# Hybrid streaming encoder layer on one core: the down projection as seven products instead of eight

## Chip, cores and metric

One Trainium2 chip, one NeuronCore. The metric is the device time of one execution in microseconds, as the median of several runs. TensorE is called PE below, VectorE DVE, ScalarE ACT, GpSimd POOL and SyncE SP.

## The reference

One layer of a streaming encoder over T = 576 tokens (512 of a prompt and 64 of a second request group that share the weights), width 1024, everything fp32. After forgetting attention, latent attention and a cross attention into 256 memory tokens come the SwiGLU feed-forward with hidden width 2816 and a last RMSNorm. The part that is changed:

```python
hf = rms_norm(x, g_ffn)
x = x + (jax.nn.silu(hf @ w_gate) * (hf @ w_up)) @ w_down
...
y = rms_norm(x, g_final)
```

The down projection multiplies a (576 x 2816) matrix by a (2816 x 1024) one.

## The kernel before

Everything is kept turned: features on the 128 partitions, tokens along the free axis (576, in two halves `x_low` and `x_high` of HT = 288). A matrix element is kept as two fp32r numbers, `hi` (a rounding, written by ACT) and `lo` (the rest, `src - hi`, written by DVE or POOL), and each product of two 128x128 and 128x288 blocks is three matmuls: hi x hi, lo-weight x hi and hi-weight x lo (`product`, lines 499 to 501).

**Front** (until about 421 us): projections, the attentions and the cross attention. The change leaves it alone.

**Gate and up** are one product of the 576 tokens with 22 pairs of a gate and an up tile. The first two pairs are done plainly; the other NW = 20 pairs go by a scheme with seven block products in place of eight (`seven`, called once per pair, 84 matmuls of 288 columns): the 2x2 blocks are (gate, up) x (features 0-511, 512-1023) for the weights and (features) x (token halves) for the input. Sums of input blocks (`tf`, then `th`/`tl`) are made once. Sums of weight blocks are made for each pair by DVE (`weight_sums`, lines 2071 to 2076) into the SBUF tile `ss` (one of them in PSUM); ACT writes the `hi` parts (`op_high`), POOL the `lo` parts of the three unsummed blocks (`op_low`, line 2395) and DVE those of the four sums (`op_rest`, line 2081). Each of the seven products has a PSUM area of its own (`W_BANK`), and DVE adds them up (lines 2116 to 2144), scales with `rstd`, lets ACT apply SiLU and writes the hidden tile `hidf[:, t, :]` (line 2154). The order of work on each engine is written out by hand; a Fori loop covers two pairs per turn.

**Down** (`down_part`): eight output tiles m of 128 features; for each, 22 hidden tiles t x two token halves x three matmuls, 132 matmuls of 288 columns, into two PSUM banks. Weights come in three pieces per output tile (8, 8 and 6 hidden tiles: `DOWN_K`); ACT and POOL split each (`down_part` on ACT, line 2409 on POOL). The hidden tiles are split once, `hidhi`/`hhi`/`hlo` by ACT (`hid_high`) and `hidlo` by DVE (`hid_rest`, line 2139). The first two output tiles are taken together while the hidden tiles are still being split. Per output tile DVE scales the sum with `rstd` (line 2189), adds it into the residual `xb` (line 2191) and adds up the squares that ACT makes for the last norm (line 2197).

**End**: the last output tile is done in two parts of 348 and 228 tokens, so that the norm of the first part (sums over the partitions as small matmuls with `ones`, line 1078; a square root on ACT; a reciprocal on DVE; transposes that spread it, line 1087) runs beside the matmuls of the second. DVE multiplies `xb` (which ACT has already multiplied with the gains) with the norm (line 2218), and SP stores `y`.

## Time and profile before

| | us |
|---|---|
| median of 3 runs (815.74 to 816.13) | 815.87 |
| span of the profiled execution, first to last instruction | 814.9 |
| PE busy in the span | 798.7 |
| DVE, ACT, POOL busy | 540.7, 408.9, 348.8 |

The profiled execution's own time is its span and the start and end of the program around it; the median lies 1.0 us above the span. Busy time is the time in which at least one instruction of the engine ran. A matmul's row lasts about twice as long as its share, since matmuls overlap each other; what one costs is read from the distance of starts. PE has 5842 matmuls, DMA moves 75.9 MB at a mean of 93 GB/s.

### The profile page before, as it was taken

What the parts mean: (1) busy time and instruction counts of PE and PEld (TensorE: products, weight loads), DVE (VectorE), ACT (ScalarE), POOL (GpSimd) and SP (SyncE); (2) the same over time, 40 slices, a digit from 0 to 9 for tenths busy, and PEclk for the clock granted to TensorE, in tenths of its full rate; (3) what the DMA queues carried; (4) which work ended last, traced back from release to release, by engine and by line L of the source; (5) the groups of instructions that cost most, each with busy time, mean ns of one, the idle gap of its engine ahead of it and who ended that gap; (6) DMA issues with size and microseconds to landing.
All of it is one profiled execution on the core that took longest, in us unless ns stands there. A gap on an engine that the chain in (4) does not pass through costs nothing.

```text
span 814.9 us, 15967 instructions
## 1 busy us (share of the span) xinstructions
PE 798.7 (98%) x5842; PEld 761.1 (93%) x5842; DVE 540.7 (66%) x970; ACT 408.9 (50%) x753; POOL 348.8 (43%) x258
## 2 busy tenths in 40 slices
PE   6999999999999999999999999999999999999996
PEld 6987998888888999998999999999999999999996
DVE  5445467887769637467599989998889985212213
ACT  7461565666677225455474555455554564322221
POOL 3655863383214546640654333333323336543420
PEclk9999999999999999999999999999999999999998
DMA  7443432110025234330133322223322232323103
GB/s 246 121 129 99 152 100 68 35 47 27 27 82 217 78 105 130 104 109 23 52 104 105 105 91 68 98 103 103 103 77 77 103 117 75 114 74 95 46 2 116
DMA packets 26518, 75.90 MB, mean 93 GB/s; under 512 B 2896, under 2 KB 7448, under 8 KB 26328
## 3 DMA queue, kind: packets, MB, share of 16 engines
q1 hardware_dynamic: 25904, 74.28, 28.4%
q10 hardware_dynamic: 560, 0.88, 0.3%
q8 instruction: 36, 0.59, 0.3%
q14 instruction: 18, 0.15, 0.1%
HBM read 68.62 MB, written 6.53 MB: 92 GB/s over the span
## 4 chain that ended last, share of the span: by engine, by line
PE 91%; DVE 3%; ACT 2%; issue 2%; DMA 1%; POOL 1%; SPq 0%; DVEq 0%; ACTq 0%
PE ps L499 28%; PE ps L500 27%; PE ps L501 27%; PE ps L658 2%; PE ps L676 2%; PE ps L517 1%; PE ps L928 1%; DMA wraw<-w_front 1%; POOL wlo L2244 1%; PE ps L525 1%; DVE xb L2218 1%; PE ps L641 1%; PE ps L913 1%; PE ps L640 1%; DVE probs L1774 0%
## 5 line engine op out<-in xcount | busy, mean ns | idle before, releaser
L499 PE MATMUL ps<-hhi,whi 128*128 128x288 f32 (+1 forms) x896 | 267.4, 298 | 6.7 <-DVE hlo L1613 5.8
L500 PE MATMUL ps<-hhi,wlo 128*128 128x288 f32 (+1 forms) x896 | 265.4, 296 | 0.0
L501 PE MATMUL ps<-hlo,whi 128*128 128x288 f32 x800 | 237.0, 296 | 0.0
L1123 ACT ACTIVATE whi<-wraw 128x1024 fp32r<-128x1024 f32 (+3 forms) x138 | 114.9, 838 | 136.2 <-PE ps L501 122.3
L499 PEld LDWEIGHTS ps<-hhi,whi 128*128 128x128 f32 x896 | 169.5, 189 | 8.5 <-DVE hlo L1613 5.7
L500 PEld LDWEIGHTS ps<-hhi,wlo 128*128 128x128 f32 x896 | 169.1, 189 | 0.2
L501 PEld LDWEIGHTS ps<-hlo,whi 128*128 128x128 f32 x800 | 150.9, 189 | 0.0
L2395 POOL TENSOR_TENSOR wlo<-wraw,whi 128x512 fp32r<-128x512 f32 x60 | 78.6, 1323 | 146.8 <-ACT whi L1123 146.8
L2244 POOL TENSOR_TENSOR wlo<-wraw,whi 128x256 fp32r<-128x256 f32 (+2 forms) x83 | 89.9, 1111 | 85.6 <-ACT whi L1123 85.4
L501 PE MATMUL ps<-hidlo,whi 128*128 128x288 f32 (+2 forms) x352 | 104.0, 296 | 0.0
L2409 POOL TENSOR_TENSOR wlo<-wraw,whi 128x1024 fp32r<-128x1024 f32 (+1 forms) x24 | 59.3, 2478 | 72.9 <-ACT whi L1123 72.9
L501 PE MATMUL ps<-tl,whi 128*128 128x288 f32 x240 | 71.4, 297 | 0.0
L500 PE MATMUL ps<-th,wlo 128*128 128x288 f32 x240 | 71.3, 297 | 0.0
L499 PE MATMUL ps<-th,whi 128*128 128x288 f32 x240 | 70.9, 295 | 0.0
L1123 ACT ACTIVATE whi<-ss 128x512 fp32r<-128x512 f32 x61 | 38.3, 631 | 63.8 <-PE ps L501 35.4
L501 PEld LDWEIGHTS ps<-hidlo,whi 128*128 128x128 f32 x352 | 66.2, 188 | 0.0
L2189 DVE TENSOR_TENSOR tmp<-ps,rstd 128x576 f32<-128x576 f32 (+2 forms) x9 | 6.2, 690 | 87.1 <-PE ps L501 87.1
L499 PE MATMUL ps<-hidhi,whi 128*128 128x288 f32 (+2 forms) x192 | 56.9, 297 | 0.0
L500 PE MATMUL ps<-hidhi,wlo 128*128 128x288 f32 (+2 forms) x192 | 56.9, 296 | 0.0
L1123 ACT ACTIVATE probs<-probs,small 128x128 f32<-128x128 f32 (+4 forms) x72 | 40.1, 557 | 32.8 <-DVE small L1774 32.4
L499 PEld LDWEIGHTS ps<-th,whi 128*128 128x128 f32 x240 | 45.2, 188 | 0.0
L500 PEld LDWEIGHTS ps<-th,wlo 128*128 128x128 f32 x240 | 45.2, 188 | 0.0
(292 smaller groups left out, 1806.7 us busy)
## 6 DMA issues: line engine op xcount, KB each, us to landing
wraw<-w_ff SPq DMA_DIRECT2D x44, 512.0 KB, 4.2
wraw<-w_front SPq DMA_DIRECT2D x41, 512.0 KB, 3.6
wraw<-w_down SPq DMA_DIRECT2D x16, 512.0 KB, 3.6
wraw<-w_down SPq DMA_DIRECT2D x8, 384.0 KB, 3.2
wraw<-w_front SPq DMA_DIRECT2D x7, 384.0 KB, 3.6
xa<-x_t SPq DMA_DIRECT2D x8, 288.0 KB, 5.0
xs<-x_t SPq DMA_DIRECT2D x7, 288.0 KB, 6.5
out_fox_k<-kt SPq DMA_DIRECT2D x4, 288.0 KB, 2.6
```

Source lines behind the costliest of these rows:

```text
L499: nc.tensor.matmul(out, lh, rh, start=start, stop=False)
L500: nc.tensor.matmul(out, ll, rh, start=False, stop=False)
L501: return nc.tensor.matmul(out, lh, rl, start=False, stop=stop)
L517: mm = nc.tensor.matmul(ps[:, bank, at + tt:at + tt + 1], source[:, 128 * tt:128 * tt + 128], ones[:, 0:1], start=True, stop=True)
L525: mm = nc.tensor.transpose(out[:, at:at + n], col[0:n, tt:tt + 1].to_broadcast([n, 128]), ident[0:n, 0:n])
L640: nc.tensor.matmul(out, q1[r][:, q], k1[r][:, ks], start=True, stop=False)
L658: mm = nc.tensor.transpose(ps[:, 2 + s % 2, 128 * kb:128 * kb + 128], probs[:, P_AT[u] + 128 * kb:P_AT[u] + 128 * kb + 128], ident[:, :])
L676: mm = nc.tensor.matmul(ps[64 * e:64 * e + 64, 4, 128 * kb:512], va[:, g, kb, h + e, :], pt[e][:, 512 * kb:512 * kb + 512 - 128 * kb], sta ...
L1123: return nc.scalar.activation(out, src, func, **kw)
L2244: mm = g.tensor_tensor(wlo[:, b % 3, c], wraw[:, b % 2, c], f(whi[:, b % 3, c]), ALU.subtract)
L2395: g.tensor_tensor(w_operand(1, j), src, f(w_operand(0, j)), ALU.subtract).then_inc(g_lo, 1)
L2409: g.tensor_tensor(ffw(n, 1, 1, w)[:, 0, :], (wraw2, wraw)[n % 4 // 2][:, n % 2, 0:w], f(ffw(n, 0, 1, w)[:, 0, :]), ALU.subtract).then_inc( ...
```

## The change

The down projection also goes by seven products. Output features are taken in 4 pairs of tiles, hidden features in three groups c (8, 8 and 6 tiles, halved: `D_KN` = 4, 4, 3), so there are ND = 12 steps s = 4c + pair, each with seven products j of 4 x 3 matmuls (3 x 3 in the last group), 12 x 7 x 3 x (4, 4, 3) = 924 matmuls in place of 1056. For this

- the sums of hidden blocks (`turns`: three differences and a fourth over all, in each group) are made by POOL (`hidden_turn`), the `hi` parts of all seven hidden operands by ACT (`hidden_high`), the `lo` parts by POOL (`hidden_low`, 20 of them) and one by DVE, each as one instruction on 4 x 288 = 1152 elements (3 x 288 = 864 in the last group);
- for each step DVE makes four sums of weight blocks, three of them in PSUM and one in the SBUF tile `s6`, and four `lo` parts, ACT seven `hi` parts and a copy of one block into PSUM, POOL three `lo` parts (`down_rest`);
- the partial sums that products 0, 2, 3 and 5 share are accumulated in one PSUM bank without being cleared (`W_STARTS`), and so are 4 and 6; between two of them someone reads the bank: in the gate/up windows ACT copies it out (`first_copy`, `chain_copy`), in the down steps DVE adds it straight into `xb` (`x1` to `x8`, `added`);
- `xb` is divided by `rstd` beforehand (POOL, `x_divided`, eight times), so that the down projection's result can be added without a scale; the last norm corrects its epsilon by `square_start`;
- PE's order in a window or step is 2, 1, 4, 3, then product 0 of the next one, then 5, 6. The last two steps (LA, LB) are interleaved by the table `ENDING`;
- the end is cut into token halves of 288 and its norm is fed by three sources (`last_columns`).

The gate/up loop is rewritten for the same order of products. Its count of matmuls stays.

```diff
+        ND = 4 * len(DOWN_K)
+        D_KN = [k // 2 for k in DOWN_K]
+        LA, LB = ND - 2, ND - 1
+        ENDING = [(LA, 2), (LA, 1), (LB, 0), (LA, 3), (LB, 2), (LA, 5), (LB, 1), (LB, 3), (LA, 4), (LB, 5), (LA, 6), (LB, 4),
+                  (LB, 6)]
+        END_HI = [(LB, 0), (LA, 6), (LB, 1), (LB, 2), (LB, 4), (LB, 3), (LB, 6), (LB, 5)]
...
+            def summed(out, j, w, x, kn):
+                for k in range(kn):
+                    (wh, wl), (xh, xl) = w(k), x(k)
+                    nc.tensor.matmul(out, wh, xh, start=k == 0 and j in W_STARTS, stop=False, skip_group_check=True)
+                    nc.tensor.matmul(out, wl, xh, start=False, stop=False, skip_group_check=True)
+                    mm = nc.tensor.matmul(out, wh, xl, start=False, stop=k == kn - 1, skip_group_check=True)
...
+            def window(q):
+                for j in (2, 1, 4, 3):
+                    part(q, j)
+                if not only(q, G):
+                    part(back(q, -1), 0)
+                else:
+                    down(0, 0)
+                for j in (5, 6):
+                    part(q, j)
...
+                if j in W_POOL:
+                    pe.wait_ge(g_lo, 4 + 3 * x + W_POOL[j])
+                elif s == 0:
+                    low_done(pe, j, (NW, None))
+                else:
+                    after(pe, d_vec, vec_at(s, f"low{j}"))
+                if s % 4 == 0:
+                    low_is_made(pe, c, j)
+                if j == 0:
+                    if s < 2:
+                        pe.wait_ge(w_hid, 4 * (NW + s - 2) + H_LOW)
+                    else:
+                        after(pe, d_vec, vec_at(s - 2, "x6"))
+                elif j == 1:
+                    if s:
+                        after(pe, d_vec, vec_at(s - 1, "x2"))
+                    else:
+                        pe.wait_ge(w_vec, V_0 + V_N * G + V_C11)
+                elif j == 4 and s < LB:
+                    if s:
+                        after(pe, d_vec, vec_at(s - 1, "x7"))
+                    else:
+                        pe.wait_ge(w_hid, 4 * G + H_C12)
+                elif j == 4:
+                    after(pe, d_vec, vec_at(LB, "low3"))
+                elif j == 6 and s < LA:
+                    after(pe, d_vec, vec_at(s, "x5"))
+                elif j == 6:
+                    after(pe, d_vec, vec_at(LB, "low4"))
+                else:
+                    after(pe, d_vec, vec_at(s, {2: "x1", 3: "x3", 5: "x4"}[j]))
+                starts = 0 if bank is not None else j
+                if bank is None:
+                    bank = bank_of(j, s % 2)
+                summed(ps[:, bank, 0:HT], starts, lambda k: [down_operand(s, lo, j)[:, 128 * k:128 * k + 128] for lo in (0, 1)],
+                       lambda k: [D_HI[c][j][:, k, :], D_LO[c][j][:, k, :]], D_KN[c])
+            part((0, None), 0)
+            window((0, None))
...
+            for s in range(LA):
+                for j in (2, 1, 4, 3):
+                    down(s, j)
+                down(s + 1, 0)
+                for j in (5, 6):
+                    down(s, j)
...
+            for s, j in ENDING:
+                if (s, j) == (LB, 6):
+                    last_columns(0)
+                down(s, j, LAST_BANK.get((s, j)))
+            last_rows(0)
+            last_columns(1)
             last_rows(1)
...
+                op_high(6, q)
+                if not only(q, 0):
+                    gate_silu(back(q))
+                chain_copy(1, q)
+                op_high(0, p)
+                if last:
+                    hidden_high(0, 1)
+                op_high(1, p)
+                op_high(2, p)
+                op_high(4, p)
+                chain_copy(2, q)
+                op_high(3, p)
...
+            HIGH_AT = {(0, 6): ((0, 5), (0, 6)), (1, 0): ((1, 0),), (2, 1): ((1, 2), (1, 1)), (2, 3): ((1, 4),), (3, 1): ((1, 3),),
+                       (3, 5): ((1, 5), (1, 6)), (5, 0): ((2, 0),), (5, 1): ((2, 1),), (5, 5): ((2, 6),), (6, 1): ((2, 2),),
+                       (6, 3): ((2, 4),), (7, 1): ((2, 3),), (7, 3): ((2, 5),)}
...
+                if s == LA - 1:
                     activation(small[0:96, S_LSD:S_LSD + 1], small[0:96, S_EPS:S_EPS + 1], ACT.Sqrt)
...
+                    pair_squares(0)
+                    down_high(LB, 0)
+
+            down_high(LA, 6)
+            for j in (1, 2, 4, 3, 6):
+                down_high(LB, j)
+            pair_squares(1)
...
+            x1(0)
+            hidden_low(0, 4)
+            for s in range(LA):
+                if s:
+                    x7(s - 1)
+                else:
+                    gate_high((G, None))
+                op_rest(6, (NW, None)) if s == 0 else down_low(s, 6)
+                down_sum_4(s + 1)
+                if s == 0:
+                    hidden((G, None))
+                x3(s)
+                down_sums(s + 1)
+                x2(s)
+                x5(s)
+                x4(s)
+                down_low(s + 1, 2)
+                x1(s + 1)
+                down_low(s + 1, 4)
+                down_low(s + 1, 3)
+                x6(s)
+                if s == 1:
+                    v.reciprocal(rstd[:, :], rstd[:, :]).then_inc(s_stdr, 1)
+            x7(LA - 1)
...
-                        mm = product(ps[:, 4 * (m % 2) + 2 + half, 0:HT], [ffw(n, lo, DOWN_K[c], 128)[:, k, :] for lo in (0, 1)],
-                                     [h_tile(t)[:, cc], hidlo[:, t, cc]], t == 0, t == FT - 1)
...
+            TURN_AT = {12: 4, 13: 3, 14: 2, 15: 5}
+            for n in range(NW + 1):
+                p = (n, None)
+                op_low(0, p)
+                op_low(1, p)
+                if 1 <= n <= KT:
+                    x_divided(n - 1)
+                elif n in TURN_AT:
+                    hidden_turn(0, TURN_AT[n])
+                elif n == NW:
+                    hidden_low(0, 0)
+                    hidden_low(0, 2)
+                    hidden_low(0, 1)
+                op_low(5, p)
...
+            MADE_AT = {(0, 0): ((hidden_low, 0, 5), (hidden_low, 0, 6)),
+                       (1, 1): ((hidden_turn, 1, 4), (hidden_turn, 1, 3), (hidden_turn, 1, 2)),
+                       (2, 1): ((hidden_turn, 1, 5), (hidden_low, 1, 0), (hidden_low, 1, 2)),
+                       (3, 1): ((hidden_low, 1, 1), (hidden_low, 1, 4), (hidden_low, 1, 3)),
+                       (4, 0): ((hidden_low, 1, 5), (hidden_low, 1, 6)), (4, 1): ((hidden_turn, 2, 4),),
+                       (5, 1): ((hidden_turn, 2, 3), (hidden_turn, 2, 2), (hidden_turn, 2, 5)),
+                       (6, 1): ((hidden_low, 2, 0), (hidden_low, 2, 2), (hidden_low, 2, 1)),
+                       (7, 1): ((hidden_low, 2, 4), (hidden_low, 2, 3), (hidden_low, 2, 5)), (8, 0): ((hidden_low, 2, 6),)}
+            hidden_low(0, 3)
+            for s in range(LA):
+                for j in (0, 1, 5):
+                    down_rest(s + 1, j)
+                    for work, c, k in MADE_AT.get((s, j), ()):
+                        work(c, k)
+                    if (s, j) == (1, 5):
+                        square_start()
+            down_rest(LB, 0)
+            pair_acc(0, slice(0, T), 1)
+            down_rest(LB, 1)
+            pair_acc(1, slice(0, T), 2)
+            down_rest(LB, 5)
+            pair_acc(2, x_low, 3)
+            pair_acc(2, x_high, 5)
...
+            for n in range(2, NW + ND):
+                sp.wait_ge(g_lo, 4 + 3 * (n - 1))
+                if n < NW:
+                    pair_load(n)
+                else:
+                    down_load(n - NW)
```

How the order moves. Each row is an instruction with what it writes and reads; x2 or x3 is a repetition. `wlo`/`whi` are weight `lo`/`hi` tiles, `wraw` raw weights, `hidlo`, `pa`, `pb`, `th`, `tl` hold operands of hidden features, `hidf` the hidden tiles.

POOL at the passage from the gate/up pairs to the down projection, before: the last pair's three `lo` parts, then the `lo` parts of down weights and nothing else.

```order
L2395 TENSOR_TENSOR wlo_69<-wraw,whi_68 128x512 x2
L2395 TENSOR_TENSOR wlo<-wraw,whi 128x512
L2409 TENSOR_TENSOR wlo_69<-wraw_151,whi_68 128x1024
L2409 TENSOR_TENSOR wlo<-wraw_151,whi 128x1024
L2409 TENSOR_TENSOR wlo<-wraw,whi 128x1024 x2
```

The same place with the change, in window G (the last pair's), behind the first two weight parts of step 0: three hidden `lo` parts, the third weight part of step 0, a hidden one, the first weight part of step 1, two hidden ones, and the other two weight parts of step 1.

```order
L2741 TENSOR_TENSOR hidlo<-hidf,hhi 128x4x288
L2741 TENSOR_TENSOR pa<-paf,hlo 128x1152
L2741 TENSOR_TENSOR hidlo<-hidf,th_133 128x4x288
L2695 TENSOR_TENSOR wlo<-wraw_143,whi 128x512
L2741 TENSOR_TENSOR hidlo<-hidf,hhi 128x4x288
L2761 TENSOR_TENSOR wlo_69<-wraw,whi_68 128x512
L2741 TENSOR_TENSOR pb<-pbf,hlo 128x1152
L2741 TENSOR_TENSOR hidlo<-hidf,th_140 128x4x288
L2761 TENSOR_TENSOR wlo_69<-wraw,whi_68 128x512
L2761 TENSOR_TENSOR wlo<-wraw,whi 128x512
```

What moved: hidden `lo` parts went from DVE (`hid_rest`) to POOL, in between the weight parts of steps 0 and 1.

DVE in one down step with the change (512-column weight blocks, the step's own last `lo` part first):

```order
L2422 TENSOR_TENSOR wlo<-s_152,whi 128x512
L2409 TENSOR_TENSOR ps<-ps,wraw 128x512
L2432 TENSOR_TENSOR xb<-ps,xb 128x288
L2415 TENSOR_TENSOR ps<-ps,wraw 128x512
L2417 TENSOR_TENSOR s_152<-wraw,ps 128x512
L2418 TENSOR_TENSOR ps<-wraw,ps 128x512
L2432 TENSOR_TENSOR xb<-ps,xb 128x288 x3
L2422 TENSOR_TENSOR wlo<-ps,whi 128x512
L2432 TENSOR_TENSOR xb<-ps,xb 128x288
L2422 TENSOR_TENSOR wlo<-ps,whi 128x512 x2
L2432 TENSOR_TENSOR xb<-ps,xb 128x288 x2
```

Only the first of these has both inputs in SBUF; before, DVE had two instructions per output tile here and a third for the squares.

ACT at the last two steps with the change: a table load and the squares of a pair of `xb` tiles stand ahead of the first weight part of step LB and of the last one of step LA.

```order
L1310 ACTIVATE whi<-wraw_143 128x384
L1310 ACT_TABLE_LOAD
L1310 ACTIVATE small<-small 96x1
L1310 ACTIVATE hidf<-xb 128x1152
L1310 ACTIVATE whi_68<-wraw 128x384
L1310 ACTIVATE whi<-s_152 128x384
```

What moved: these two weight parts (the last two rows) now queue behind the table load, the square root and the squares on ACT.

## Rows read from the trace of the kernel before

**Rows 1.** The page: busy time of all engines, and the slices of PE

```profile
PE 798.7 (98%) x5842; PEld 761.1 (93%) x5842; DVE 540.7 (66%) x970; ACT 408.9 (50%) x753; POOL 348.8 (43%) x258
...
PE   6999999999999999999999999999999999999996
...
PEclk9999999999999999999999999999999999999998
```

**Rows 2.** Timeline of DVE, 716 to 806 us: start, length, engine, line, tiles, idle before and releaser

```profile
716.64 0.76 DVE L2189 TENSOR_TENSOR tmp<-ps,rstd 128x576 f32<-128x576 f32 x1 [12.94 <-PE ps L501]
...
734.23 0.76 DVE L2189 TENSOR_TENSOR tmp<-ps,rstd 128x576 f32<-128x576 f32 x1 [13.17 <-PE ps L501]
...
787.02 0.76 DVE L2189 TENSOR_TENSOR tmp<-ps,rstd 128x576 f32<-128x576 f32 x1 [13.16 <-PE ps L501]
...
806.27 0.39 DVE L2189 TENSOR_TENSOR tmp<-ps,rstd 128x228 f32<-128x228 f32 x1
...
809.36 2.18 DVE L2218 TENSOR_TENSOR xb<-xb,ps 128x456 f32<-128x456 f32 x3 [0.73 <-PE ps L1087]
```

**Rows 3.** Lines of POOL apart: count, ns min/median/max, first and last start, forms

```profile
L2395 POOL TENSOR_TENSOR wlo<-wraw,whi x60: 1279/1292/2412, 433.3 to 651.5; 128x512 fp32r<-128x512 f32 x60
L2409 POOL TENSOR_TENSOR wlo<-wraw,whi x24: 1839/2394/6269, 656.8 to 783.2; 128x1024 fp32r<-128x1024 f32 x16, 128x768 fp32r<-128x768 f32 x8
L2339 POOL TENSOR_TENSOR sqacc<-sqacc,tmp x6: 1412/1424/1612, 173.6 to 279.4; 128x576 f32<-128x576 f32 x6
```

**Rows 4.** Timeline of POOL and DVE in moments of 433 to 438 us and at 681 us

```profile
434.56 2.41 POOL L2395 TENSOR_TENSOR wlo<-wraw,whi 128x512 fp32r<-128x512 f32 x1
435.74 1.78 DVE L2081 TENSOR_TENSOR wlo<-ss,whi 128x512 fp32r<-128x512 f32 x1
...
678.96 6.27 POOL L2409 TENSOR_TENSOR wlo<-wraw,whi 128x768 fp32r<-128x768 f32 x1 [4.07 <-ACT whi L1123]
```

**Rows 5.** Timeline of ACT, POOL and DVE in one gate/up pair, 543 to 547 us

```profile
543.60 2.54 POOL L2395 TENSOR_TENSOR wlo<-wraw,whi 128x512 fp32r<-128x512 f32 x2 [2.56 <-ACT whi L1123]
...
544.49 0.69 DVE L2073 TENSOR_TENSOR ss<-ps,wraw 128x512 f32<-128x512 f32 x1
...
545.21 1.48 DVE L2075 TENSOR_TENSOR ss<-wraw,ss 128x512 f32<-128x512 f32 x1
```

**Rows 6.** Groups by form on ACT: busy us and mean ns

```profile
L1123 ACT ACTIVATE whi<-wraw 128x512 fp32r<-128x512 f32 x60 | 37.4, 628 | 21.8 <-PE ps L501 21.8
L1123 ACT ACT_TABLE_LOAD x13 | 16.7, 1283 | 1.9 <-PEq L2735 1.7
...
L1123 ACT ACTIVATE pp<-ps 128x288 f32<-128x288 f32 x20 | 7.9, 394 | 0.0
```

**Rows 7.** Groups by form on DVE: busy us and mean ns

```profile
L2081 DVE TENSOR_TENSOR wlo<-ps,whi 128x512 fp32r<-128x512 f32 x19 | 12.9, 679 | 0.0
...
L2144 DVE TENSOR_TENSOR tmp<-ps,tmp 128x288 f32<-128x288 f32 x20 | 9.1, 456 | 8.3 <-PE ps L501 8.3
...
L1994 DVE RECIPROCAL small<-small 128x1 f32<-128x1 f32 x16 | 2.4, 151 | 0.0
L2218 DVE TENSOR_TENSOR xb<-xb,ps 128x1044 f32<-128x1044 f32 x2 | 2.4, 1239 | 1.6 <-PE ps L1087 1.6
...
L1878 DVE RECIPROCAL small<-small 128x10 f32<-128x10 f32 x8 | 1.6, 204 | 0.0
```

**Rows 8.** Timeline at the first pair, 439 to 444 us

```profile
439.81 1.34 DVE L2045 TENSOR_TENSOR tl<-tf,th 128x1152 fp32r<-128x1152 f32 x1
...
440.51 1.15 ACT L1123 ACTIVATE hhi<-tf 128x1152 fp32r<-128x1152 f32 x1
```

**Rows 9.** One line of PE, the first factor's products with `th`: ns, first and last start

```profile
L499 PE MATMUL ps<-th,whi x240: 291/296/298, 443.0 to 659.8; 128*128 128x288 f32 x120
```

**Rows 10.** Timeline of PE's small matmuls in the last 15 us

```profile
800.38 0.67 PE L1078 MATMUL ps<-ones,sqacc 128*116 128x1 f32 x6
...
803.98 0.47 PE L1078 MATMUL ps<-ones,sqacc 128*114 128x1 f32 x4
```

863 lines of the change are left out of this document (508 added, 355 removed).

## Prediction

> **What bounds the kernel now.** The page says it at once: PE is busy 98% of the span, in every slice from the second to the last but one at 9 or more, with the clock at full speed [rows 1]. So the path is PE's count of matmuls, except at the very end. The next view is the timeline of DVE in the down projection: it wakes when an output tile is complete, at 716.64 and then at 734.23, having sat idle for 13.17 us [rows 2]. One output tile is 132 matmuls and takes 17.59 us, so a matmul of 288 columns costs 133.3 ns and nothing but PE sets the pace there. The last row of PE's work is released at 806.27 and the span ends at 814.9: a tail of 8.6 us in which DVE ends at 809.36 + 2.18 = 811.54 and the last store takes 3.4 us [rows 2].
>
> POOL is busy 43% of the span [rows 1]. That average hides the question of this change: what POOL gets to do in one short stretch.
>
> **What is saved.** 1056 - 924 = 132 matmuls, exactly one output tile: -17.6 us. The weight sums, adds and splits that come in exchange lie on DVE, ACT and POOL. A product is 12 matmuls, 1.6 us; a gate/up window and a down step of groups 0 and 1 are seven of them, 11.2 us; a step of group 2 is 63 matmuls, 8.4 us.
>
> **DVE and ACT in a down step** are covered. DVE has seven adds of 288 at 0.45, four sums and four `lo` parts of 512 at 0.68 [rows 7]: 8.6 of 11.2 us. ACT has seven conversions at 0.63 [rows 6], a copy and at most three hidden parts of 1152 at 1.15 [rows 8]: 8.5 us. The gate/up windows: DVE 8.7 us, ACT 7.0, POOL three parts at 1.29 [rows 3] and one `x_divided` of 576 at 1.42 [rows 3]: 5.3. The tightest wait there is product 5 for ACT's second copy: product 3 ends at 6.4 us of the window, the copy takes 0.39 [rows 6], product 5 is due at 8.0. I cost the windows at nothing; if this cover is gone, see the third rival.
>
> **POOL between window G and step 4.** POOL's price for 512 elements is 1.29 us, for 1024 it is 2.39, for 576 it is 1.42 [rows 3]; so 2.15 ns per element and 0.19 us once, and I take 2.66 us for a hidden operand of 1152 and 2.04 for one of 864 (no row shows either; the straight proportion from 512 gives 2.90, that from 1024 gives 2.69; I take the slope, since 576 lies on it). Three of these follow each other wherever the table puts them.
>
> Window G: the second weight part needs ACT's conversion behind product 1 (done at 3.2 us) and a hidden conversion, so POOL starts it at 4.7 and ends it at 6.0; only then comes `hidden_low(0, 0)`, ending at 8.7. PE wants it for product 0 of step 0 after four products, at 6.4. From there POOL is a server without pause until the end of step 0: from 4.7 three weight parts (3.8) and six hidden parts (16.0) end at 24.5 us, and PE's last product of step 0, which needs the sixth, is due at 11.2 + 6 x 1.6 = 20.8. That is 3.7 us late with nothing else counted.
>
> Step 1 to 4: POOL waits for product 1 of step 1 (starts 3.9 us into the step), then has nine weight parts (11.4), eleven hidden ones (29.3) and `square_start` (about 2.1, bounded by 1.42 for its first half and 0.7 to 1.4 for the second) before PE's last product of step 4, due at 3 x 11.2 + 9.6 = 43.2. It ends at 46.7: 3.5 us late. So at least 7.2 us of stall.
>
> On top of it comes the port. A DVE instruction with both inputs in SBUF and a POOL instruction exclude each other: `ss<-wraw,ss` took 1.48 us beside POOL's two parts, while `ss<-ps,wraw`, with one input in PSUM, took its usual 0.69 beside the same two [rows 5]. POOL pays as well: a part of 1.29 took 2.41, and the DVE instruction behind it 1.78 instead of 0.68 [rows 4]. In step 0 DVE has four such instructions (a hidden `lo` part 1.34 [rows 8], scale 0.68, one weight `lo` 0.62, half a hidden tile 0.37): +3.0 us, and in steps 2 to 4 one of 0.65 each: +1.9. Working the same chain through with them gives 6.8 us of stall to the end of step 0 and 5.5 in steps 1 to 4: **+12.3 us**. The bounds: 7.2 without the port, and with 2.90 instead of 2.66 for seventeen instructions, 4.1 more, 16.4. From step 5 on, groups of three are 864 long (6.1 us, and 3.8 of weight parts, in 11.2) and POOL catches up.
>
> The Trainium skill, in "SBUF — State Buffer", section "SBUF: two separate sides", states that this pair of ports is an exclusive lock held for the whole instruction, not a share of bandwidth. The two rows above show that, with 6.27 us for a part of 768 beside a chain of DVE instructions [rows 4] as the strongest case. By that rule the sum has +12.3; if the two only shared bandwidth it would have about +7.2.
>
> **Start of the sevens.** The scheme starts before its first copy is out: product 0 of the first pair is followed at once by product 2 into the same bank, and ACT copies in between only after SiLU and the conversion that ends at 441.66 [rows 8]. Before, product 2 of this pair began at 443.0 [rows 9], two products after product 0, which thus ended at 441.4. The copy is done at about 442.1: +0.7, later products having slack. Bounds 0 and +1.0. The reciprocal of 576 elements on DVE behind it costs 5.9 ns per element by the step from 151 ns (1) to 204 ns (10) [rows 7], 3.5 us; the next part PE waits for comes 8 us later, so nothing is added.
>
> **The last two steps.** At the end of step 9 ACT has its last weight part at 7.7 us of 8.4, then a table load of 1.28 [rows 6], a root and the squares of 1152 elements, and only then the first weight part of step LB (ready 2.5 us into the ending, POOL's part 3.5; PE wants it at 2.4: +1.1) and the last one of LA (3.0). Behind this one DVE queues a part, four sums, an add, a part and the add `x1(LB)`, 3.9 us at these prices for 384 and 288 elements, so that product 2 of LB begins at 7.1 instead of 6.0: +1.1. Together +2.2; bounds 0 and 3.
>
> **The small matmuls.** Before, 13 of them lay in the last tile's stream [rows 10]: 787.02 to 806.27 is 19.25 us where a tile takes 17.59 [rows 2]. Nine now lie there: -0.5.
>
> **The tail.** After the last product: add 0.45, squares of 576 0.69, nine small matmuls 0.8, root 0.3, reciprocal 0.2; then DVE has four instructions of 288 (each 0.37 behind the other), one of 1152 (by 1.24 for 1044 [rows 7], 1.36) and four more: 7.0 us with the gaps of 0.05, against 811.54 - 806.27 = 5.3 before. The last store is about as large. +1.6; bounds 0.8 and 2.5.
>
> **Sum**: -17.6 + 12.3 + 0.7 + 2.2 - 0.5 + 1.6 = -1.3 us, so a span of 813.6, and with the 1.0 us by which the median lies above the span, **814.5 us**. With all low bounds: -17.6 + 7.2 + 0 + 0 - 0.5 + 0.8 = -10.1, 805.8; with all high ones: -17.6 + 16.4 + 1 + 3 - 0.5 + 2.5 = +4.8, 820.7. A measurement of this kernel can tell about 0.2%, 1.6 us, from no change: the sum lies just inside it, and the gain is eaten by the work that comes with it.
>
> **Rivals.**
> 1. *The hidden parts are covered.* If POOL's operands are ready in time (because it gets through 1152 elements in some 2.2 us, or the waits are looser than I read them), only the other terms stand: 814.5 - 12.3 = 802.2 us. POOL's 43% speaks for it, and that each weight part before waited for ACT; the count of instructions against it. Half of this, the port costing nothing, is 809.4.
> 2. *POOL's queue costs more* (the other side: slower). One mechanism: each hidden operand on POOL costs 2.90 us, in proportion to 1.29 for 512 [rows 3], and the stall is 16.4: 818.6 us. It decides from 2.84 us per operand on (3.0 us more over seventeen). Against it: 2.39 for 1024. The Trainium skill, "GPSIMD Engine Reference", section "3.1 Elementwise — side-by-side cycle accounting", puts POOL at about 2.6 cycles per element of a two-input operation, an estimate of 2.2 ns at the 1.2 GHz that it divides by, which is the slope of rows 3.
> 3. *The gate/up windows lose.* Copies from a bank that PE wants next stand in each window. If the second copy comes 0.2 us after product 5 is due, twenty windows lose 4 us: 818.5 us. For it: ACT's queue has four conversions ahead of the copy; against it: 1.2 us of slack by the row.
> 4. *The change does not do what it says*: the number of matmuls is in the program's listing, so this could only be that accumulation makes them longer; I give it nothing.
>
> **Chances.** The sum with its bounds 0.60 (of it 0.32 faster, 0.20 same, 0.08 slower), rival 1 0.14, rival 2 0.16 (0.02 same), rival 3 0.10 (0.03 same). Faster 0.46, same 0.25, slower 0.29. Range 804 to 820: it takes in the bounds of the sum but for the last 2 us at the low end and 1 at the high end, and both slower rivals; rival 1's 802 is left out. Since both signs hold much, the likeliest case's own range is 806 to 820.
>
> **What would show it.** In the profile after: PE idle before the first product of step 0 for about 2.4 us, and about 12 us in all until step 4, put down to POOL's hidden `lo` parts or the weight parts behind them; POOL without a pause there, with 1152 elements at 2.66; no idle PE in steps 5 to 9 and in the windows; two gaps of about 1 us in the ending; a tail of 10.2 us. The forecast is wrong if PE's idle time in that stretch is below 7 us or above 17, or if the windows are not 11.2 us apart.

## The result and the profile after

The change makes the kernel slower: 820.27 us median (819.91 to 820.99, 4 runs) against 815.81 (815.21 to 816.13, 4 runs) beside it, a ratio of 1.0057, 95% interval 1.0043 to 1.0072. So it is 0.6% slower, a small difference but clear of the noise. The forecast was 814.5 with a range to 820.0 and faster as the likeliest sign: wrong in the sign, and 0.3 us outside the range. The profiled execution has a span of 819.0, where 813.6 were forecast.

The page: busy time, and the slices of PE, POOL and of the granted clock.

```profile
PE 788.6 (96%) x5733; PEld 748.8 (91%) x5733; DVE 561.1 (69%) x1052; ACT 450.9 (55%) x856; POOL 439.9 (54%) x320
...
PE   7999999999999999999999999999999988989985
...
POOL 3665963383114547541644445434553377999852
PEclk9999999999999999999999999999999999999997
```

PE is busy 10.1 us less than before [rows 1] in a span that is 4.1 us longer: 14 us of idle time are new. POOL went from 43% to 54%, and its slices 33 to 38, the stretch from 655 to 780 us, stand at 7 to 9. The timeline of PE names the idle time: at the end of a row stand the idle time in front of it and who ended it. These are the gaps from the start of the sevens (the scheme with seven products) to the last product, but for one of 0.18 us at 703.66. G is the last gate/up window, and "product 3 of step 0" is j = 3 of s = 0, whose matmuls read the hidden operand (0, 3): group c = 0, j = 3.

```profile
441.85 0.37 PE L1174 MATMUL ps<-th,whi 128*128 128x288 f32 x1 [0.59 <-ACT tmp L1310]
...
451.77 0.37 PE L1174 MATMUL ps<-hhi,whi 128*128 128x288 f32 x1 [1.71 <-ACT sqacc L1310]
...
665.73 0.39 PE L1174 MATMUL ps<-hhi,whi 128*128 128x288 f32 x1 [3.15 <-issue]
...
666.40 0.44 PE L1174 MATMUL ps<-hhi,whi 128*128 128x288 f32 x1
...
679.36 0.37 PE L1174 MATMUL ps<-hhi,whi 128*128 128x288 f32 x1 [2.31 <-DVE xb L2432]
...
717.76 0.40 PE L1174 MATMUL ps<-hhi,whi 128*128 128x288 f32 x1 [0.73 <-POOL wlo L2761]
...
728.55 0.37 PE L1174 MATMUL ps<-hhi,whi 128*128 128x288 f32 x1 [0.93 <-DVE xb L2432]
...
732.55 0.37 PE L1174 MATMUL ps<-hlo,whi 128*128 128x288 f32 x1 [0.58 <-issue]
...
735.16 0.37 PE L1174 MATMUL ps<-pa,whi 128*128 128x288 f32 x1 [0.78 <-DVE xb L2432]
...
790.30 0.40 PE L1174 MATMUL ps<-tl,whi 128*128 128x288 f32 x1 [1.08 <-POOL wlo L2761]
...
794.24 0.37 PE L1174 MATMUL ps<-hhi,whi 128*128 128x288 f32 x1 [1.16 <-DVE xb L2432]
```

With that one they are 13.2 us: 0.59 at the start of the sevens, 1.71 in front of product 2 of window 1, 8.7 from window G to step 4, 2.24 in the ending. The row behind 665.73 shows the second thing: the next group of three matmuls starts 0.67 us later, where three take 0.40. The windows of the same trace (PE, PEld, DVE, ACT and POOL busy, then the granted clock):

```profile
664.00:667.00 3.00, 1.27 (x6) 1.30 (x7) 1.97 (x4) 2.76 (x4) 3.00 (x2) 0.82 0.02 5
667.00:670.00 3.00, 3.00 (x17) 3.00 (x16) 1.20 (x2) 0.00 (x0) 3.00 (x2) 0.61 0.00 0
679.00:682.00 3.00, 2.64 (x12) 2.67 (x13) 2.83 (x6) 1.08 (x2) 3.00 (x2) 0.60 0.00 0
```

Behind both long gaps the clock granted in the window falls to 0.61 and 0.60, a mixture of the levels 1.2 and 2.4 GHz (0.50 and 1.00); the lower one is called the half clock below. Six groups of three take 3.99 us there (665.73 to 669.72 at the first) instead of 2.40. Behind a short gap the first group takes 0.07 more as well; so the half clock costs 1.5 us each time here. A third thing is in every gap: the idle time is counted from the modelled end of a matmul, 0.30 us behind its start, though the next may start after 0.13. From 440.96, the last start before the first gap, to 441.85 are 0.89 us, of which 0.59 are called idle. With the slower first group a gap costs 0.24 us more than its row says.

What held product 3 of step 0 for 2.31 us is seen on POOL and DVE. The timeline of POOL:

```profile
671.43 1.79 POOL L2695 TENSOR_TENSOR wlo<-wraw,whi 128x512 fp32r<-128x512 f32 x1 [0.58 <-ACT whi L1310]
673.17 3.20 POOL L2741 TENSOR_TENSOR hidlo<-hidf,hhi 128x1152 fp32r<-128x1152 f32 x1
677.26 1.27 POOL L2761 TENSOR_TENSOR wlo<-wraw,whi 128x512 fp32r<-128x512 f32 x1 [0.89 <-ACT whi L1310]
```

That of DVE beside it, the `lo` part of sum 6 and, behind it, the add that product 3 waits for:

```profile
673.76 3.17 DVE L2324 TENSOR_TENSOR wlo<-s,whi 128x512 fp32r<-128x512 f32 x1
...
678.77 0.45 DVE L2432 TENSOR_TENSOR xb<-ps,xb 128x288 f32<-128x288 f32 x1
```

**The sum as it came out**, from the start of the gated part to the end of the last product: -17.6 for the tile, +13.2 idle, +2.6 for starting again (11 x 0.24), +3.0 for the half clock, -0.2 for the small matmuls: +1.0, where 412.0 to 806.8 after against 412.3 to 806.3 before is +0.8. The tail has the rest. The timeline of DVE there:

```profile
806.80 0.46 DVE L2432 TENSOR_TENSOR xb<-ps,xb 128x288 f32<-128x288 f32 x1 [0.93 <-PE ps L1176]
...
810.33 0.17 DVE L2507 RECIPROCAL small<-small 96x3 f32<-96x3 f32 x1 [1.81 <-ACT small L1310]
```

That of ACT:

```profile
807.30 0.68 ACT L1310 ACTIVATE hidf<-xb 128x576 f32<-128x576 f32 x1 [1.62 <-DVE xb L2432]
```

And that of PE, behind the last product:

```profile
808.12 0.64 PE L1283 MATMUL ps<-ones,sqacc 128*96 128x1 f32 x6 [1.11 <-ACT hidf L1310]
808.63 1.46 PE L1283 MATMUL ps<-ones,hidf 128*96 128x1 f32 x12
810.56 0.74 PE L1291 MATMUL ps<-ident,small 96*128 96x96 f32 x3 [0.47 <-DVE small L2507]
```

From the end of the last product to the end of the span it is 12.2 us, before it was 8.6. I had counted nine small matmuls at 0.8 us; the nine of the code are 18 in the profile, 6 and 12, from 808.12 to 810.1. +0.8 + 3.6, less 0.3 by which this execution was ahead at the start, is 4.1: the difference of the two spans.

### The profile page after: what moved, and what is told of

The parts are those of the page before. It is cut to its first block, busy times and chain, and to the rows that moved or that the text cites. A ratio compares the mean times of both kernels' runs of the same rounds, so it can differ in the third digit from the quotient of the medians.

```text
span 819.0 us, 16026 instructions
## 1 busy us (share of the span) xinstructions
PE 788.6 (96%) x5733; PEld 748.8 (91%) x5733; DVE 561.1 (69%) x1052; ACT 450.9 (55%) x856; POOL 439.9 (54%) x320
## 4 chain that ended last, share of the span: by engine, by line
PE 76%; DVE 9%; issue 5%; POOL 4%; ACT 4%; DMA 1%; SPq 0%; DVEq 0%; ACTq 0%; POOLq 0%
PE ps L1174 12%; PE ps L1176 12%; PE ps L1175 12%; PE ps L650 11%; PE ps L651 10%; PE ps L652 10%; PE ps L809 2%; PE ps L827 2%; DVE tf L2279 1%; PE ps L1079 1%; ACT whi L1310 1%; POOL wlo L2761 1%; PE ps L668 1%; DVE wlo L2324 1%; DMA wraw<-w_front 1%
## 5 line engine op out<-in xcount | busy, mean ns | idle before, releaser
L1310 ACT ACTIVATE whi<-wraw 128x512 fp32r<-128x512 f32 (+3 forms) x150 | 112.8, 755 | 94.6 <-PE ps L1176 49.3
L2695 POOL TENSOR_TENSOR wlo<-wraw,whi 128x512 fp32r<-128x512 f32 x63 | 86.0, 1379 | 130.4 <-ACT whi L1310 130.3
L650 PE MATMUL ps<-hhi,whi 128*128 128x288 f32 x480 | 144.7, 302 | 5.8 <-DVE hlo L1851 5.5
L651 PE MATMUL ps<-hhi,wlo 128*128 128x288 f32 x480 | 143.2, 298 | 0.0
L1174 PE MATMUL ps<-hhi,whi 128*128 128x288 f32 x412 | 123.3, 299 | 10.3 <-DVE xb L2432 4.6
L1175 PE MATMUL ps<-hhi,wlo 128*128 128x288 f32 x412 | 122.8, 298 | 0.0
L1174 PE MATMUL ps<-th,whi 128*128 128x288 f32 x281 | 83.1, 296 | 0.6 <-ACT tmp L1310 0.6
L1175 PE MATMUL ps<-th,wlo 128*128 128x288 f32 x281 | 83.3, 296 | 0.0
L1176 PE MATMUL ps<-tl,whi 128*128 128x288 f32 x272 | 80.5, 296 | 0.0
L1310 ACT ACTIVATE whi<-ps 128x512 fp32r<-128x512 f32 (+1 forms) x92 | 50.5, 583 | 44.8 <-DVE s L2319 28.6
L2432 DVE TENSOR_TENSOR xb<-ps,xb 128x288 f32<-128x288 f32 x86 | 38.0, 452 | 29.4 <-PE ps L1176 29.2
L1174 PEld LDWEIGHTS ps<-th,whi 128*128 128x128 f32 x281 | 53.1, 189 | 0.8 <-DVE wlo L2324 0.8
```

The source lines that it names most:

```text
L650: nc.tensor.matmul(out, lh, rh, start=start, stop=False)
L651: nc.tensor.matmul(out, ll, rh, start=False, stop=False)
L1174: nc.tensor.matmul(out, wh, xh, start=k == 0 and j in W_STARTS, stop=False, skip_group_check=True)
L1175: nc.tensor.matmul(out, wl, xh, start=False, stop=False, skip_group_check=True)
L1176: mm = nc.tensor.matmul(out, wh, xl, start=False, stop=k == kn - 1, skip_group_check=True)
L1310: return nc.scalar.activation(out, src, func, **kw)
```

## The experiments

Each was timed against the kernel before on the same chip; ratios are to that, with after at 1.0057. A thousandth is 0.8 us, and "less than after" or "less than e8" is a difference of ratios put in us. The intervals of the ratios reach 0.0010 to 0.0016 to either side (0.0019 in e15), so two kernels that differ by less than some 1.6 us are not told apart by their times, only by their traces, which are of one execution each.

### e1: the first hidden part earlier on POOL

```diff
+                if n == NW:
+                    hidden_low(0, 0)
                 op_low(0, p)
                 op_low(1, p)
...
                 elif n == NW:
-                    hidden_low(0, 0)
```

> Edit: POOL makes hidden operand (0, 0) ahead of the weight parts 0 and 1 of step 0 instead of behind them, where it had nothing to do (2.23 us of idle time in front of these two parts in the trace of after). PE waited 3.15 us for this operand in front of product 0 of step 0, and the granted clock was 0.61 in the 3 us behind the gap. Theory A (a gap costs its idle time and then some 1.8 us of matmuls at half the clock behind it): the gap goes, and the time falls by 3.15 + 0.16 + 1.8 = 5.1 us if nothing else is late, by 3 us at least if the gap in front of product 3 of step 0 grows. Rival B (only idle time counts, POOL is the bound until step 4 and the stall only moves): POOL starts the chain 2.65 us earlier, so the sum of idle time until step 4 falls by 2.65 at most, and the time by no more.

Measured: 819.81 us, 1.0049 (1.0035 to 1.0063), so 0.7 us less, which is within the noise and no more than rival B allowed. The gap of 3.15 is down to 0.29, but two others are there: 1.74 in front of product 5 of window G, and 3.38 in front of product 3 of step 0. The idle time until step 4 adds up to 8.7 us as before the edit; even the 2.65 of rival B were not won. The timeline of POOL shows the first of the two at its root:

```profile
657.10 3.20 POOL L2741 TENSOR_TENSOR hidlo<-hidf,hhi 128x1152 fp32r<-128x1152 f32 x1
```

That of DVE beside it:

```profile
657.67 3.17 DVE L2324 TENSOR_TENSOR wlo<-s,whi 128x512 fp32r<-128x512 f32 x1
```

And that of PE, where it arrives:

```profile
665.63 0.37 PE L1174 MATMUL ps<-hhi,whi 128*128 128x288 f32 x1 [1.74 <-ACT sqacc L1310]
```

The low part of sum 6 has both inputs in SBUF; at this place it took 0.68 us in after and 3.17 here: it starts 0.57 behind POOL's part and ends 0.54 behind it. Everything behind it in DVE's queue is 2.5 us late, then ACT's copy, then PE. The operand was made in POOL's free time and paid for by DVE.

### e2: the reciprocal in four slices

```diff
-            v.reciprocal(stdr[:, :], rstd[:, :]).then_inc(s_stdr, 1)
...
+            for n in range(5):
+                window((n, None))
+                if n < 4:
+                    v.reciprocal(stdr[:, 144 * n:144 * n + 144], rstd[:, 144 * n:144 * n + 144]).then_inc(s_stdr, 1)
```

> Edit: the reciprocal of 576 elements (3.75 us on DVE) is cut into four of 144, one at the end of each of the windows 0 to 3, where DVE waits 1.33 us for PE; POOL's x_divided moves three windows later. Theory A (the gap of 1.71 us in front of product 2 of window 1 is this reciprocal: it holds low part 6, the sums, ACT's conversion and the copy behind it in ACT's queue): the gap goes and the time falls by 1.7 + 0.16 = 1.9 us. No fall of the clock followed this gap, so nothing more. Rival B (the gap is ACT's own queue of two conversions and the copy): the gap stays at over 1 us and the time within 0.5 us.

Measured: 818.84 us, 1.0035 (1.0021 to 1.0049), 1.8 us less, and the gap in front of product 2 of window 1 is gone: theory A for the cause of the gap. In after the chain could be read off: a reciprocal of 3.75 us at 443.16, low part 6 behind it, the sums, ACT's conversion of `s` at 450.23, and in ACT's queue behind it the copy that frees the bank. DVE's timeline of after:

```profile
443.16 3.75 DVE L2347 RECIPROCAL stdr<-rstd 128x576 f32<-128x576 f32 x1
446.82 1.02 DVE L2324 TENSOR_TENSOR wlo<-s,whi 128x512 fp32r<-128x512 f32 x1
...
449.45 0.69 DVE L2319 TENSOR_TENSOR s<-wraw,ps 128x512 f32<-128x512 f32 x1
```

ACT's:

```profile
450.23 1.08 ACT L1310 ACTIVATE whi<-ps 128x512 fp32r<-128x512 f32 x2 [4.31 <-DVE s L2319]
451.20 0.42 ACT L1310 ACTIVATE sqacc<-ps 128x288 f32<-128x288 f32 x1
```

Not all of the gain lasts. In the traced execution PE begins window G 2.0 us earlier, beyond the 0.5 by which it was ahead at the start of the sevens, but at step 5 only 0.5 of that is left. The half clock behind the gap of 3.15 lasts about twice as long as in after:

```profile
663.00:666.00 3.00, 2.77 (x11) 2.80 (x12) 0.47 (x1) 1.26 (x2) 3.00 (x3) 0.50 0.02 5
666.00:669.00 3.00, 3.00 (x14) 3.00 (x14) 2.52 (x2) 0.00 (x0) 2.34 (x1) 0.50 0.00 0
```

Then gaps of 1.30, 0.49, 0.81 and 0.78 us stand in step 0, where after has the one of 2.31.

### e3: the two long gaps filled

```diff
+                if (s, j) == (0, 0):
+                    pe.wait_ge(w_hid, 4 * (NW + s - 2) + H_LOW)
+                    for n in range(23):
+                        nc.tensor.matmul(ps[:, 0, 0:HT], W_X[6][0][:, n % 4, 0:128], W_X[6][0][:, n % 4, :], start=True, stop=True)
...
+                for n in range(more):
+                    xh = D_HI[0][4][:, n % 4, :]
+                    mm = nc.tensor.matmul(ps[:, 3, HT:512], xh[:, 0:128], xh[:, 0:512 - HT], start=True, stop=True,
+                                          skip_group_check=True)
```

> Edit: nothing waits less; 23 matmuls of 288 columns whose sums are overwritten stand in front of product 0 of step 0, and 22 of 224 columns into unused columns of a bank behind product 4 of step 0, so that PE works through the gaps of 3.15 and 2.31 us. Theory A (behind these two gaps PE runs at half the clock for about 1.8 us of lost time each): the granted clock stays at 1.00 throughout, and the time falls by 1.8 to 3.6 us; less than 3.6 if the second gap grows because PE comes to it earlier. Rival B (the fall of the clock costs nothing on the path, since PE waits again behind it anyway): time within 0.5 us of after. Rival C (the fillers overrun the gaps): up to 0.5 us slower than after.

Measured: 819.39 us, 1.0045 (1.0032 to 1.0059): 1.0 us less, with intervals that overlap those of after; by its trace PE is 1.85 us earlier in step 2 (at product 3: 701.63 against 703.66, having started 0.18 earlier) and 1.8 us at step 5. The fillers of the second gap also disturb what products 4 and 6 of step 0 sum up in their bank, on which no wait and no duration depends. The clock is at 1.00 from 660 to 700 us. So by the traces the half clock did cost time on the path, at the low end of theory A, but not all of the 3.0 us: a gap of 0.81 in front of product 6 of step 0 is new, which with its start gives 1.05 back. POOL's hidden part for it ends at 683.52, hardly earlier than in after (683.96), and product 6 starts at 683.62.

### e4: POOL's hidden parts made small

```diff
-                g.tensor_tensor(D_LO[c][j], D_SRC[c][j], f(D_HI[c][j]), ALU.subtract).then_inc(h_lopool[0], 1)
+                g.tensor_tensor(D_LO[c][j][:, :, 0:8], D_SRC[c][j][:, :, 0:8], f(D_HI[c][j])[:, :, 0:8], ALU.subtract)\
...
-                       lambda k: [D_HI[c][j][:, k, :], D_LO[c][j][:, k, :]], D_KN[c])
+                       lambda k: [D_HI[c][j][:, k, :], D_HI[c][j][:, k, :]], D_KN[c])
```

> Leaves out: the hidden lo operands of the down products that POOL makes are computed for 8 of 288 columns only, and the third matmul of each product reads the hi operand in their place; the count of matmuls is unchanged. Theory A (all of the idle time of PE between window G and step 4, 8.8 us with 2.3 at steps 1 and 2 among it, is POOL's time for hidden parts and the port that they hold, and the half clock behind it another 3.5): the time falls by 8.8 + 1.1 + 3.5 = 13.4 us, to about 807. Rival B (a part of it is DVE's and ACT's own queues: gate, hidden, sums): idle time of 2 us or more is left in that stretch, and the time stays above 809.

The kernel leaves out most of POOL's hidden `lo` parts. Measured: 809.75 us, 0.9925 (0.9912 to 0.9939), 10.8 us less than after. Of the 8.7 us of idle time from window G to step 4 there are 0.77 (product 0 of step 0, for a weight part) and 0.19 left. POOL's hidden parts, with the port, are the cause of that stall and of the half clock behind it; 2.6 us less came back than theory A said: 1.0 of idle time is left, I had put 1.8 on each half clock where the rows have 1.5, and the tail of the profiled execution was 0.7 longer.

### e5: the first hidden part on DVE

```diff
+            hidden_low(0, 0)
             window((G, None))
...
                 elif n == NW:
-                    hidden_low(0, 0)
                     hidden_low(0, 2)
```

> Edit: hidden operand (0, 0) is made by DVE between the windows G-1 and G, where it waits 2.09 us for PE, instead of by POOL. The run e1 made it earlier on POOL, and DVE's low part of sum 6 (both inputs in SBUF) then took 3.17 us beside it instead of 0.68, which opened a gap of 1.74 in front of product 5. Theory A (that gap was the port: a POOL operand of 1152 laid beside a DVE instruction of the two-SBUF kind): with the operand on DVE neither gap is there; the first product of step 0 starts without more than 0.5 us of idle time (weight part 0 as in e1), the granted clock stays at 1.00 behind it, and the time falls by 3 to 5 us against after. Rival B (the gap comes from the earlier order, POOL or not): product 5 or 2 waits again for over 1 us, and the time is that of e1.

Measured: 818.54 us, 1.0030 (1.0020 to 1.0041), 2.2 us less. Neither the gap at product 0 nor that at product 5 is there, which is the port theory of e1. But the gap in front of product 3 of step 0 is now 4.75 us, and the clock is at 0.50 behind it, for over 5 us: most of the time saved at one product was lost at the next one that waits. The timeline of PE:

```profile
676.66 0.58 PE L1174 MATMUL ps<-hhi,whi 128*128 128x288 f32 x1 [4.75 <-DVE xb L2433]
```

And the window behind it:

```profile
677.00:680.00 3.00, 3.00 (x14) 3.00 (x14) 2.22 (x6) 1.17 (x3) 3.00 (x2) 0.50 0.00 0
```

### e6: the residual's add first

```diff
                     gate_high((G, None))
+                    x3(0)
                 op_rest(6, (NW, None)) if s == 0 else down_low(s, 6)
...
-                x3(s)
+                else:
+                    x3(s)
```

> Edit: in step 0 DVE adds x3(0) right behind gate_high, ahead of the low part of sum 6, of sum 4 of step 1 and of the gate's hidden. Theory A (the gap of 2.31 us in front of product 3 of step 0 is DVE's queue: the low part took 3.17 us beside POOL's operand (0, 3) and x3 stood four instructions behind it): x3 ends when product 2 has ended plus some 0.5 us, the gap is gone or under 0.5 us, and the clock stays at 1.00 behind it: 2.3 + 0.16 + 1.8 = 4.3 us less, if POOL's own lateness (product 5 and 6 of step 0) does not take it back. Rival B (POOL is the bound of step 0): the gap moves to product 0 of step 1, 5 or 6 of step 0, and the time falls by less than 1.5 us.

Measured: 820.44 us, 1.0055 (1.0041 to 1.0069): nothing. The gap of 2.31 went, one of 1.81 came in front of product 5, whose add `x4` is further down the same queue. Alone, it is rival B by the time.

### e7: the order of the ending

```diff
                 if s == LA - 1:
+                    down_high(LB, 0)
+                    down_high(LA, 6)
                     activation(small[0:96, S_LSD:S_LSD + 1], small[0:96, S_EPS:S_EPS + 1], ACT.Sqrt)
                     pair_squares(0)
-                    down_high(LB, 0)
-
-            down_high(LA, 6)
```

> Edit: ACT converts weight part 0 of step LB and sum 6 of step LA ahead of the table load, the root and the squares of the first pair. Theory A (both gaps of the ending, 1.08 and 1.16 us, are these 2.5 us on ACT): both gaps go, 2.2 + 0.3 = 2.5 us less. Rival B (the second gap is DVE's queue): only the first goes, 1.2 us less.

Measured: 819.78 us, 1.0043 (1.0029 to 1.0056), 1.1 us less. By the trace the first gap is gone and the second is 0.66; from 735.2 us to the first small matmul behind the last product it takes 2.0 us less than in after. So the first gap was ACT's order. What is left of the second is DVE's queue, rival B: its low part of sum 6 starts at 787.50 and takes 1.24 us beside a part of POOL, where such a part of 384 elements takes 0.55 alone, and the add that PE waits for starts at 791.72. The result lies between the two theories. But that execution's last small matmuls took 3.47 us to the transposes instead of 2.44, and gave 1.0 of it back. The granted clock tells why. In after it is at 1.00 until 809 us, when most of them are done:

```profile
806.00:809.00 3.00, 1.89 (x20) 1.73 (x18) 1.72 (x2) 0.68 (x1) 0.00 (x0) 1.00 0.00 0
```

In e7 it is down from the first of them on, behind a gap of 1.11 us:

```profile
806.00:809.00 3.00, 2.79 (x18) 2.83 (x18) 0.61 (x1) 0.06 (x1) 0.00 (x0) 0.50 0.51 178
```

### e8: e2, e5, e6 and e7 together

> Edit: the sliced reciprocal (e2), the operand on DVE (e5), the early add (e6) and the order of the ending (e7) together. Theory A (each gap of PE has its own cause and costs idle time, 0.16 to start again and, above 2 us, the half clock behind it): 1.9 + 3 to 5 + 2 to 4.3 + 2.5, so 9 to 13 us less than after, 807 to 811, faster than before by 0.5 to 1%. Rival B (POOL is the bound from window G to step 4 and what one edit gives the next wait takes): 4 to 6 us less, 814 to 816, the same as before.

Measured: 813.48 us (811.82 to 815.48, 11 runs), 0.9978 (0.9968 to 0.9988): 6.4 us less than after, the sum of the four alone (1.8 + 2.2 + 0.2 + 1.1 = 5.3) and a little more, between the two theories. Together they beat the kernel before, barely. e5 and e6 lie in one stretch and need each other: from the start of window G to that of step 5 the traces have 80.8 us in after, 79.3 in e5, 79.3 in e6 and 76.7 here. The longest gap left is 1.80 us in front of product 3 of step 0, and five of 0.57 to 0.93 follow it until step 4. The executions of e8 scatter over 3.7 us; their mean granted clock is 0.993 in the three fastest and 0.990 or 0.991 in the five slowest.

### e9, e10, e11, e12 and e16: on top of e8

```diff
-            last_columns(1)
+            last_columns(1, (15, 0), 6)
+            last_columns(1, (14,), 7)
...
+            one_square(7, "x5")
             last_root(0)
-            half_squares(3, x_high, ((LB, "x7"),))
+            one_square(6, "x7")
```

> Edit on top of e8: the squares of the last pair's second half are taken row by row; row 15 is squared and its columns are summed, with the accumulated ones, before the last add is out, so that 6 of the 18 rows of small matmuls and a square of 288 instead of 576 stand between the last product and the root. Theory A (the tail of 12.2 us in after, where 10.2 were forecast, is these 18 rows at 1.98 us and more where the clock is down): 1.3 us less than e8, about 812.2. Rival B (what moves ahead still holds PE's queue): less than 0.5.

Measured: 811.44 us, 0.9948 (0.9935 to 0.9962), 2.4 us less than e8; from the last gap of the ending to the end of the span the traces have 24.5 and 23.2 us, the 1.3 of theory A.

```diff
                     hidden_low(0, 1)
+                    hidden_low(0, 3)
                 op_low(5, p)
...
-            hidden_low(0, 3)
             for s in range(LA):
```

> Edit on top of e8: POOL makes hidden operand (0, 3) ahead of weight part 5 of step 0, not behind it. In e8 it ended at 671.17 and PE stood 1.80 us in front of product 3, with matmuls 0.24 us apart for 3 us behind it. Theory A (each gap has its own cause, and a part moved ahead closes it): 2.4 us earlier, gap gone, clock held: 1.8 + 0.16 + 1.5 = 3.5 less than e8 if the next parts are in time. Rival B (POOL is the bound of step 0): the gap goes to product 5 or 6, and 1 us or less is won.

Measured: 813.64 us, 0.9978 (0.9969 to 0.9988), as e8. The gap at product 3 is 1.10 and one of 2.42 stands in front of product 0 of step 1, put down to POOL's weight part, which the hidden part now precedes. That is rival B's course, by way of another product.

e11 gives (1, 4) to DVE:

```diff
                 down_low(s + 1, 3)
+                if s == 3:
+                    hidden_low(1, 4)
                 x6(s)
...
-                       (3, 1): ((hidden_low, 1, 1), (hidden_low, 1, 4), (hidden_low, 1, 3)),
+                       (3, 1): ((hidden_low, 1, 1), (hidden_low, 1, 3)),
```

> Edit on top of e8: hidden operand (1, 4) is made by DVE at the end of step 3 instead of by POOL. POOL has no pause from 697 to 736 us in e8 and PE waits 0.72, 0.93, 0.57 and 0.81 us there. Theory A (POOL is the bound of steps 2 to 4): 2.7 us of POOL gone, three of the four gaps go, 2.3 + 0.5 = 2.8 us less. Rival B (DVE's queue: x1 and x3 behind a low part that the port holds for 2.4 us): DVE gets 1.3 us more, and the gaps in front of x3 stay or grow: within 1 us of e8.

Measured: 811.16 us, 0.9946 (0.9933 to 0.9960), 2.6 us less than e8. But from 697 us to the last gap of the ending the traces say 88.58 in e8 and 87.19 here: 1.4. One wait of four is gone (0.93), one has shrunk from 0.57 to 0.35. One reason for the rest is that the traced execution of e8 is the fastest of its 11, 1.7 us under its median. The clock behind the gap of 1.80 us looks like another. The window behind it in the trace of e8:

```profile
673.00:676.00 3.00, 3.00 (x17) 2.98 (x16) 2.97 (x6) 0.88 (x2) 3.00 (x2) 0.65 0.01 3
```

And in that of e11:

```profile
673.00:676.00 3.00, 2.49 (x17) 2.02 (x16) 2.97 (x5) 0.41 (x2) 3.00 (x2) 1.00 0.00 0
```

Both are behind the same gap of 1.80 us in front of product 3 of step 0. But between these two executions the held clock won nothing. From that gap to product 6 of step 0 it is 7.67 us in both, since the time went into the next wait, in front of product 5. In e8:

```profile
677.09 0.37 PE L1175 MATMUL ps<-hlo,whi 128*128 128x288 f32 x1 [0.88 <-DVE xb L2436]
```

And in e11, where a new one of 0.34 in front of product 0 of step 1 adds to it:

```profile
677.64 0.37 PE L1175 MATMUL ps<-hlo,whi 128*128 128x288 f32 x1 [1.81 <-DVE xb L2436]
```

> The edits of e9, e10 and e11 on top of e8. Theory A: 1.3 + 3.5 + 2.8 = 7.6 us less than e8, 806, 1.2% faster than before. Rival B (POOL and the port are the bound between window G and step 4, so that the gains don't add up): 2 to 4 us less than e8, 809.5 to 811.5.

Measured: 810.61 us, 0.9935 (0.9922 to 0.9949), 3.5 less than e8, rival B. With e10 left out again:

> e8 with the edits of e9 and e11, without that of e10, which won nothing. Theory A (the two gains lie in different stretches and add up): 2.0 + 2.3 us less than e8, ratio 0.992 to before. Rival B (part of e11's gain was that the clock happened to stay up behind its gap of 1.80 us): the time is that of e9 less 1.4 us, 810, ratio 0.9935.

Measured: 809.85 us, 0.9932 (0.9918 to 0.9945). That is rival B's 810, but the interval holds theory A's 0.992 too, and rival B's reason, the clock, is the one that the two traces above don't bear out. It is the lowest median, within the noise of e12: 0.7% faster than the kernel before and 1.25% than the change as it was made.

### e13, e14, e15: four gaps in the kernel before

```diff
+                if n in (9, 12, 15, 18):
+                    pe.wait_ge(x_hf, KT + n // 3 - 2)
...
+                if 2 <= m <= 5:
+                    v.reciprocal(ut[:, 0:250], rstd[:, 0:250]).then_inc(x_hf, 1)
```

> Edit of the kernel before: at four places of the down projection (behind output tiles 2 to 5) PE waits for a reciprocal of 150 elements on DVE, 1.1 us by 3.75 us for 576; nothing else changes. Theory A (a gap costs its idle time and some 0.16 us to start again, and below about 1.7 us nothing more): four gaps of 1.2 us, 5.4 us slower than before, the clock at 1.00. Rival B (every gap lowers the clock behind it): 12 us slower.

> The same with 250 elements, 1.7 us each: four gaps of 1.8 us. In this case's runs a gap of 1.80 was followed by matmuls 0.24 us apart in two kernels and not in a third, and one of 1.71 never. Theory A (no clock lost): 4 x 1.96 = 7.8 us slower than before. Rival B (the clock is lost behind each): 15 us slower. A mixture lies between, and the four places may differ.

> The same with 400 elements, 2.6 us each: four gaps of 2.7 us. Theory A (behind such a gap the granted clock is at half for some 3.6 us, 1.8 us lost): 4 x (2.7 + 0.16 + 1.8) = 18.6 us slower than before. Rival B (only idle time counts): 11.4 us slower.

Measured: 822.25 us, 1.0080 (1.0065 to 1.0096); 827.67, 1.0145 (1.0129 to 1.0160); 832.32, 1.0213 (1.0194 to 1.0232). The gaps were 1.23, 1.85 and 2.79 us each. In e13 that is 6.6 us slower than before, near theory A's 5.4. In e14 it is 12.0, between 7.8 and 15. In e15 it is 16.6, between 11.4 and 18.6. The edit shown is that of e14. The timeline of PE in e14, four equal gaps:

```profile
717.87 0.37 PE L499 MATMUL ps<-hidhi,whi 128*128 128x288 f32 x1 [1.85 <-issue]
...
739.20 0.37 PE L499 MATMUL ps<-hidhi,whi 128*128 128x288 f32 x1 [1.86 <-issue]
...
758.88 0.37 PE L499 MATMUL ps<-hidhi,whi 128*128 128x288 f32 x1 [1.85 <-issue]
...
780.06 0.37 PE L499 MATMUL ps<-hidhi,whi 128*128 128x288 f32 x1 [1.85 <-issue]
```

The windows of e14 behind the first gap and behind the second:

```profile
720.00:723.00 3.00, 3.00 (x17) 3.00 (x17) 0.98 (x2) 1.46 (x2) 0.00 (x0) 0.66 0.61 175
...
740.00:743.00 3.00, 3.00 (x24) 3.00 (x23) 2.19 (x2) 1.36 (x2) 0.96 (x1) 1.00 0.34 63
```

From one gap to the next it is 21.33, 19.68 and 21.18 us, where a tile takes 17.59 [rows 2]: 3.74, 2.09 and 3.59. The second is 1.86 idle and 0.23 to start again; the others have 1.5 to 1.65 more, with the half clock in the window. In e13 no gap has it (1.46 to 1.62 us each); in the profiled execution of e15 none has it either. Its timeline of PE:

```profile
718.48 0.37 PE L499 MATMUL ps<-hidhi,whi 128*128 128x288 f32 x1 [2.79 <-issue]
...
739.10 0.37 PE L499 MATMUL ps<-hidhi,whi 128*128 128x288 f32 x1 [2.79 <-issue]
```

And its windows behind the same two gaps:

```profile
720.00:723.00 3.00, 3.00 (x25) 3.00 (x24) 0.76 (x1) 1.46 (x2) 0.00 (x0) 1.00 0.63 175
740.00:743.00 3.00, 3.00 (x25) 3.00 (x24) 1.34 (x2) 1.46 (x2) 0.00 (x0) 1.00 0.60 172
```

20.62 from gap to gap is 2.79 + 0.24 above a tile. That execution took 828.4 us; the other three took 830.6, 834.1 and 834.5, so 2 to 6 us more, about what one to four half clocks cost. These have no trace, but the mean granted clock was measured in each and goes the same way: 0.996 in the first, then 0.994, 0.989 and 0.989. So theory A of e15 is right in its sum for some executions and wrong as a law: a gap of 2.79 can go without the half clock, one of 1.80 can have it.

## Why the prediction was wrong

1. **The tile**, -17.6: right.
2. **POOL between window G and step 4**, +12.3: 8.7 us, near the low bound of 7.2. The price of an operand of 1152 was right (2.66 forecast, 2.65 to 2.69 undisturbed in the rows; for 864, 2.04 and 2.06), and so was the place, by e4. The gap in front of product 0 was 3.15 for 2.4; to the end of step 0 it was 5.5 for 6.8, in steps 1 to 4 3.2 for 5.5. The forecast had POOL without a pause until the end of step 0; the trace has it waiting for ACT 0.58 and 0.89 us in step 0, and 1.43 and 0.83 ahead of the one wait that was forecast, for product 1 of step 1 (1.35), so from there on it had no arrears. The product that waited in step 0 was another one: number 3, for DVE's add, behind a low part that took 3.17 us beside POOL's operand. The port entered the sum as 3.0 us of delay of POOL in step 0. POOL's rows there are only some 1.3 longer than undisturbed (1.79, 3.20 and one of 2.87); the rest of the harm came through DVE's queue, as e1 and e6 show. A DVE instruction of two SBUF inputs waits for the end of POOL's: this is the exclusive lock that the prediction cited from the Trainium skill ("SBUF — State Buffer", "SBUF: two separate sides"), and the trace agrees with 3.17 for 0.68, ending 0.56 behind POOL's part.
3. **What a gap costs beside its idle time**: no term. This is the step that failed: the sum took every gap at its idle time alone, and left out two terms. The half clock behind two gaps is 3.0 us and starting again 2.6 (11 x 0.24), together 5.6. That this is as much as the whole miss of the span (819.0 against 813.6) is luck, since the other errors cancel, as summed up below. It is also not all lost time: with the two long gaps filled (e3) PE gained 1.85 us, not 3.0 and two starts. Taken by stretch, the way from window G to step 4 lost 8.7 + 7 x 0.24 + 3.0 = 13.4 us where 12.3 were forecast, and is 1.1 of the miss; the reciprocal of point 4, put at nothing, is 1.95 with its start, and the tail 2.0. The rows of before could not give the price: from 9.5 us to its last product its clock is at 1.00 and PE's longest idle time is 0.95 us. The Trainium skill, "TensorE: Matmul & The Clock Gate", section "Part 1: The HAM clock gate", states that the default is the halved clock, that activity releases it, and that the windows in which it is measured run free of the program. That equal gaps fare differently in e14 fits this.
4. **Start of the sevens**, +0.7: 0.59, right. But "the next part PE waits for comes 8 us later, so nothing is added" was wrong: the part was in time, the copy behind it in ACT's queue was not. 1.71 us, and 1.8 by e2. I had looked at whom DVE serves, and not at who stands behind that one.
5. **The last two steps**, +2.2: 2.24, both places right; in the second gap ACT's order is only half of it, as e7 leaves 0.66 of its 1.16 to DVE's queue.
6. **The small matmuls**, -0.5: -0.2, as the nine instructions that were set against 13 rows of before are 18 rows. **The tail**, +1.6: 3.6. Of the 2.0 too little, 1.2 are the small matmuls, by the same mistake; 0.5 is the last store's (3.9 for 3.4).
7. The windows at nothing: right, no idle time from 452 to 662 us. The third rival did not come.

The errors had both signs: -3.6 for the stall, +5.6 for what gaps cost, +1.7, -0.1, +0.3, +2.0, and -0.3 by which this execution was ahead when the stretch began: 5.6, against 5.4 of the spans (the median lies 1.3 above this span, where 1.0 was added). The rival on the slower side (818.6 by POOL's price) was nearer in time and wrong in its mechanism, as POOL's price was the forecast one.

What stays open: which executions lose the clock behind a gap cannot be chosen here, and how much of each median is that. That e11 has 2.6 us of which 1.4 are removed waits rests on single traces; e16, 1.3 below e9 by the ratios, agrees, within the noise.

## What to carry to other kernels

Where PE runs without idle time, price a gap in its stream as idle time, plus a quarter of a microsecond, plus a chance of the half clock. In the traces of this case 15 of 24 gaps of 1.80 us and more had it and none of 1.74 and less; it cost 1.5 us, and by the distance of the matmuls 2.5 to 2.7 in e5 and e2, where it lasted longer. Between the traces of e8 and e11 it cost nothing, as the next product would have waited anyway. At the very end, among small matmuls, it also followed a gap of 1.11 (e7). A saving of matmuls that is paid in elementwise work has to be checked in the one stretch where that work bunches, for the engine's queue and for the queue behind the engine that waits for its port. Fixing one gap hands its time to the next late part (e1, e5, e6, e10 gave 0 to 2.2 us of 3 to 5): edits in different stretches added up (e9, e11), and edits in one stretch paid when the next late part was fixed with them (e5 and e6 in e8).

## What was not expected of the hardware

- A gap of 1.80 us in front of the same product was followed by the half clock in e8 and not in e11; of four equal gaps of 1.85 in one execution two were. Gaps of 1.71 to 1.74 were not in any trace, nor the four of 2.79 in one.
- Matmuls were 0.24 us apart for some 3.5 us behind most gaps with the half clock, but for 6.1 us in e2 (behind a gap of 3.15, as in after) and 5.5 in e5 (4.75).
- A DVE instruction held for 3.17 us by POOL's, once in after and twice within 15 us in e1; the row of before by which I had priced such a wait has 1.78 [rows 4].
- Small matmuls at the end, 18 rows: 2.4 us to the transposes in one execution, 3.5 in another, of the same code. In the first the clock was still at 1.00 for most of them, in the second at 0.50.
